# Experts with 96 numbered slots each, packed into 12 passes of 128 slots

## The chip, the cores and the metric

The kernel runs on one core of a Trainium2 chip. The metric is device time in microseconds (us), the median of the runs shown: 1235.19 us for the kernel before (three runs, 1234.54 to 1235.68). All data are float32 (one routing table is made of float16).

## The reference, cut to what matters

A two-layer decoder trunk processes 512 prompt tokens and 8 sample tokens (520 rows of 1024 channels). In both layers a mixer is followed by a mixture of experts, and only the latter changes:

```python
# moe_ffn(h, router_w, router_bias, w1, w3, w2): 16 experts, top 2, D_EXPERT = 256
scores = softmax(tok @ router_w); sel = scores + router_bias
# the best of 4 groups of 4 experts, and in it the best 2 experts -> eidx, gate
a = einsum('md,edf->mef', tok, w1); b = einsum('md,edf->mef', tok, w3)
g = silu(a) * b * combine[..., None]      # combine is zero for experts not chosen
out = einsum('mef,efd->md', g, w2)
```

Each row goes to 2 of 16 experts, so there are 1040 pairs of a row and an expert per layer, 65 per expert on average. The reference, run on its drawn inputs, fills the experts unevenly: in layer 0 the fullest have 145, 111 and 94 rows, in layer 1 they have 135, 106 and 88. Every other expert has fewer. An expert's weights are 3 MB: w1 and w3 (1024 x 256 each) and w2 (256 x 1024).

## The kernel before, in words

The kernel is written by hand, engine by engine: every engine has its own list of instructions, in the order of the code, and semaphores join them. Nothing else sets the order. Weight loads go through the queue of SyncE (SP), gathers and scatters of rows through that of GpSimd (POOL).

**Router** (`Router`). TensorE makes the logits; VectorE picks the experts. A matmul with a lower-triangular matrix gives each pair its rank in its expert. VectorE then writes, for each pair, a one-hot row of its slot (rank modulo 128) and a table of values by (part of 128 ranks, expert); ten float16 matmuls turn these into a table of which token sits in which slot of each pass (L1165).

**Passes** (`experts`). Each of the 16 experts gets one pass of 128 slots, whether or not they are filled. Step i on TensorE: the up matmuls of expert i (`up`, L1487: 8 blocks of 128 channels, each with 512 moving columns, w1 beside w3, against 128 stationary columns of rows), the transposes of the next expert's rows (`turn_x`, L1481), the down matmuls of expert i-1 (`down`, L1498: 2 halves by 2 blocks), and the transposes of the gated values (`turn_g`, L1492). ScalarE (silu, half of the copies) and VectorE (gate, the other half) empty PSUM. POOL gathers the rows four passes ahead and scatters the results. Four sets of weight buffers are in use; the load of expert i+4 waits until the down matmuls of expert i are done (`y_done`).

**Excess.** Ranks of 128 and more go through extra passes (`FurtherPasses`, `extra_passes`), one expert at a time, each a chain of transposes, up, gate, transposes and down, with nothing beside it. Their number is read from memory at run time. With the counts above there is one in each layer.

Where the text names a *shape* of a matmul, it means the part of TensorE's array that it uses: rows of the stationary operand by its columns, with a column position that follows from the output's partitions. Two places before the experts use fewer than 128 columns in a way that matters here. L325 (the input projection of the 8 sample tokens) does

```python
for j in range(4):
    last = pe.matmul(bank(k, u % 2)[32 * j:32 * j + NS, 0:P], tile_cols(kk, c // 3, t),
                     W[:, (c + 1) % 2, kk, j * P:(j + 1) * P], start=kk == 0, stop=kk == KT - 1)
```

so four matmuls, each of a 32-column group of its own, stand behind one another. L379 (the attention values) uses 64-column groups, but the heads of one batch are all even or all odd, so that successive matmuls use the same 64 columns. L828 and L829 (sample attention) use the same 32 columns in turn, one with 128 rows of the array, the other with 64 (35 filled).

Of the kernel before, what the change touches and what calls it, by code (L numbers as in the profile page):

```python
# [20 lines left out]
P = 128  # L21
# [16 lines left out]
MAX_EXTRA = 8  # L38
# [15 lines left out]
def constants():  # L54
# [35 lines left out]
    c["eidx"] = np.tile(np.arange(16, dtype=np.float32), (P, 1))  # L90
    c["mhalf"] = np.full((P, 1), -0.5, np.float32)
# [1004 lines left out]
class Router:  # L1096


    def __init__(self, k, st, l):
# [11 lines left out]
        self.beyond, self.part = sb("rank_beyond", [P, 6, 2 * NT]), sb("rank_part", [P, 5, 2 * NT])  # L1111
        self.val = sb("token_value", [P, 2, NT, NE])
        self.valr = sb("token_value_by_part", [P, 2 * NT, 5, NE], F16)
# [39 lines left out]
    def pe_tables(self, pe):  # L1153
        k = self.k

        pe.wait_ge(self.chosen, 1)
        flat = lambda x: x[:].rearrange("p t e -> p (t e)")
        pe.matmul(bank(k, 6)[:, 0:NT * NE], cst(k, "before"), flat(self.A), start=True, stop=False)
        pe.matmul(bank(k, 6)[:, 0:NT * NE], cst(k, "ones"), flat(self.C), start=False, stop=True)
        pe.matmul(bank(k, 6)[:, NT * NE:(NT + 1) * NE], cst(k, "ones"), self.tot[:], start=True, stop=True  # L1160
                  ).then_inc(self.ranked, 1)

        pe.wait_ge(self.slots, 1)
        for n in range(2 * NT):
            last = pe.matmul(bank(k, 7)[:, 256:256 + 5 * NE], self.SL[:, n], self.valr[:, n].rearrange("p r e -> p (r e)"),  # L1165
                             start=n == 0, stop=n == 2 * NT - 1)
        last.then_inc(self.tabled, 1)
# [5 lines left out]
    def dve(self, dve, ch):  # L1173
# [6 lines left out]
        dve.memset(self.beyond[:, 5], 0.0)  # L1180
# [57 lines left out]
        L(last)  # L1238

# [7 lines left out]
        for r in range(1, 5):  # L1247
            last = dve.tensor_scalar(self.beyond[:, r], rank, P * r - 0.5, None, ALU.is_gt)
        L(last)
        L(tt(self.part[:], self.beyond[:, 0:5], self.beyond[:, 1:6], ALU.subtract))  # L1250
        L(tt(self.valr[:], self.val[:].rearrange("p j t e -> p (j t) e").unsqueeze(2).to_broadcast([P, 2 * NT, 5, NE]),
             self.part[:].rearrange("p r n -> p n r").unsqueeze(3).to_broadcast([P, 2 * NT, 5, NE]), ALU.mult))
        L(dve.tensor_reduce(slot, self.beyond[:, 1:5].rearrange("p r n -> p n r"), AX, ALU.add))
        L(dve.scalar_tensor_tensor(out=slot, in0=slot, scalar=float(-P), in1=rank, op0=ALU.mult, op1=ALU.add))
# [3 lines left out]
        L(dve.tensor_copy(k.table[:], bank(k, 7)[:, 256:256 + 5 * NE]))  # L1258
        place(k, l, dve, ch, k.table[:, 0:NE], self.flag, 0).then_inc(self.ready, 1)
# [90 lines left out]
NW = 4  # L1350


def load_expert(k, sp, l, slot, e, done):

    A = k.A
    w13, w2 = (k.w13a, k.w2a) if slot < 2 else (k.w13b, k.w2b)
    slot %= 2
    sp.dma_start(w13[:, slot, :, 0:DE], A["moe_w1"][l, e].rearrange("(k p) f -> p k f", p=P)).then_inc(done, 16)
    sp.dma_start(w13[:, slot, :, DE:2 * DE], A["moe_w3"][l, e].rearrange("(k p) f -> p k f", p=P)).then_inc(done, 16)
    sp.dma_start(w2[:, slot], A["moe_w2"][l, e].rearrange("(k p) n -> p k n", p=P)).then_inc(done, 16)  # L1360


def first_experts(k, sp, l, e0, e1):

    for e in range(e0, e1):
        load_expert(k, sp, l, e, e, k.w_moe[l][e])


class FurtherPasses:


    def __init__(self, k, st, l):
# [4 lines left out]
        self.den = sb("weight_sum", [P, 2, NT])  # L1377
        self.T, self.flag = sb("table", [P, MAX_EXTRA]), sb("flags", [P, 2, MAX_EXTRA])

# [11 lines left out]
    def dve(self, dve, ch):  # L1391
        k, l, L, tt = self.k, self.l, ch.link, dve.tensor_tensor
        ex, cum = self.ex, self.cum
        for r in range(1, 5):
            last = dve.tensor_scalar(ex[:, 0, (r - 1) * NE:r * NE], k.counts[:], float(P * r), None, ALU.is_gt)
# [12 lines left out]
        L(dve.tensor_copy(self.xf[:, MAX_EXTRA:MAX_EXTRA + 1], cum[:, 4 * NE - 1:4 * NE]))  # L1408
        L(dve.tensor_copy(k.extras[l][:], self.xf[:]))
        L(tt(self.M[:], self.M[:], over_j(k.table[:, NE:5 * NE]), ALU.mult))  # L1410
        L(dve.tensor_reduce(self.T[:], self.M[:], AX, ALU.add))
        L(dve.memset(k.get[l][:, NE + MAX_EXTRA:NE + MAX_EXTRA + 1], 8192))
        return place(k, l, dve, ch, self.T[:], self.flag, NE)


def experts(k, st, l):
# [12 lines left out]

    (e_w, e_got, e_put, e_columns, e_x_turned, e_x_kept, e_h, e_silu, e_g, e_g_turned, e_gT, e_y, e_y_kept) = (  # L1430
        sem("e_" + n) for n in ("w", "got", "put", "columns", "x_turned", "x_kept", "h_done", "silu_done", "g_ready",
                                "g_turned", "gT_kept", "y_done", "y_kept"))
    pass_sem = sem("carried")
    w_in = k.w_moe[l]
    w13 = lambda s: (k.w13a, k.w13b)[s // 2][:, s % 2]
    w2 = lambda s: (k.w2a, k.w2b)[s // 2][:, s % 2]
    further, further_ready = FurtherPasses(k, st, l), sem("further_ready")
    block = st.enter_context(nc.Block())

    def extra_passes(engine, body):  # L1440

        engine.wait_ge(further_ready, 1)
        n = engine.value_load(k.extras[l][0:1, MAX_EXTRA:MAX_EXTRA + 1], min_val=0, max_val=MAX_EXTRA)
# [5 lines left out]
    def _(sp):  # L1449
        for i in range(NW):  # L1450
            sp.wait_ge(got[i], 16)
        for e in range(k.n_ahead[l], NW):
            load_expert(k, sp, l, e, e, w_in[e])
        with sp.Fori(1, NE // NW) as q:
            for c in range(NW):
                rows = [A[n][l, bass.ds(4 * q + c, 1)].rearrange("o (k p) f -> p (o k) f", p=P)
                        for n in ("moe_w1", "moe_w3", "moe_w2")]
                b, s = (k.w13a, k.w13b)[c // 2], c % 2
                sp.wait_ge(y_done, 4 * q + (c - 3))
                sp.dma_start(b[:, s, :, 0:DE], rows[0]).then_inc(w_in[c], 16)  # L1460
                sp.dma_start(b[:, s, :, DE:2 * DE], rows[1]).then_inc(w_in[c], 16)
                sp.dma_start(w2(c), rows[2]).then_inc(w_in[c], 16)
        sp.wait_ge(y_done, NE - 3)

        def body(j):
            e = sp.value_load(k.extras[l][0:1, bass.ds(j, 1)], min_val=0, max_val=NE - 1)
            rows = [A[n][l, bass.ds(e, 1)].rearrange("o (k p) f -> p (o k) f", p=P)
                    for n in ("moe_w1", "moe_w3", "moe_w2")]
            sp.wait_ge(e_y, j)
            sp.dma_start(k.w13a[:, 0, :, 0:DE], rows[0]).then_inc(e_w, 16)  # L1470
            sp.dma_start(k.w13a[:, 0, :, DE:2 * DE], rows[1]).then_inc(e_w, 16)
            sp.dma_start(w2(0), rows[2]).then_inc(e_w, 16)
        extra_passes(sp, body)

    @block.tensor
    def _(pe):
        ident = cst(k, "ident")

        def turn_x(slot):
            for kk in range(KT):  # L1480
                last = pe.transpose(bank(k, kk // 4)[:, (kk % 4) * P:(kk % 4 + 1) * P],  # L1481
                                    XG[:, slot, kk * P:(kk + 1) * P], ident)
            return last

        def up(slot, b):
            for kk in range(KT):
                last = pe.matmul(bank(k, 2 + b), XT[:, kk], w13(slot)[:, kk], start=kk == 0, stop=kk == KT - 1)  # L1487
            return last

        def turn_g():  # L1490
            for f in range(2):
                last = pe.transpose(bank(k, 4)[:, f * P:(f + 1) * P], G[:, f * P:(f + 1) * P], ident)  # L1492
            return last

        def down(slot):
            for hh in range(2):
                for f in range(2):
                    last = pe.matmul(bank(k, 5 + hh), GT[:, f], w2(slot)[:, f, 512 * hh:512 * hh + 512],  # L1498
                                     start=f == 0, stop=f == 1)
            return last  # L1500

        def step(q, c):

            i = 4 * q + c
            pe.wait_ge(x_kept, 2 * (i + 1))
            pe.wait_ge(w_in[c % 4], 48 * (q + c // 4 + 1))
            if not isinstance(i, int) or i >= 2:
                pe.wait_ge(g_ready, i - 1)
            up(c % 4, c % 2).then_inc(h_done, 1)
            if c < NE - 1:  # L1510
                pe.wait_ge(got[(c + 1) % NW], 16 * (q + (c + 1) // NW + 1))
                turn_x((c + 1) % NW).then_inc(x_turned, 1)
            if not isinstance(i, int) or i >= 1:
                pe.wait_ge(gT_kept, i)
                if not isinstance(i, int) or i >= 2:
                    pe.wait_ge(y_kept, 2 * (i - 1))
                down((c - 1) % 4).then_inc(y_done, 1)
            pe.wait_ge(g_ready, i + 1)
            turn_g().then_inc(g_turned, 1)
# [3 lines left out]
        for c in range(3):  # L1523
            step(0, c)
        with pe.Fori(0, 3) as q:
            for c in range(3, 7):
                step(q, c)
        step(0, NE - 1)
        pe.wait_ge(gT_kept, NE)
        pe.wait_ge(y_kept, 2 * (NE - 1))  # L1530
        down((NE - 1) % 4).then_inc(y_done, 1)

        def body(j):
            pe.wait_ge(e_got, 16 * j + 16)
            turn_x(0).then_inc(e_x_turned, 1)
            pe.wait_ge(e_x_kept, 2 * j + 2)
            pe.wait_ge(e_w, 48 * j + 48)
            up(0, 0).then_inc(e_h, 1)
            pe.wait_ge(e_g, j + 1)
            turn_g().then_inc(e_g_turned, 1)  # L1540
            pe.wait_ge(e_gT, j + 1)
            down(0).then_inc(e_y, 1)
# [566 lines left out]
```

## Time and profile before

| | |
|---|---|
| median of 3 runs | 1235.19 us |
| profiled execution: its own time | 1238.57 us |
| span of its instructions | 1236.6 us |
| TensorE busy | 1006.5 us (81%) |
| VectorE / POOL / ScalarE busy | 481.4 / 291.2 / 195.6 us |
| mean granted TensorE clock | 0.868 |
| layer 0: first transposes of the experts to the last down matmul | 616.2 to 820.0 us |
| layer 1: the same | 974.2 to 1177.9 us |

The experts take a third of the span. The table is read from the timeline of TensorE: a row there gives the start and the length of a run of like instructions, and the distance from one start to the next is what it costs the engine. A float32 matmul of the code stands in the trace as two instructions (8 up matmuls are 16 rows), and the length of a row holds some time in which the next one already runs.

### The profile page before, as it was taken

Reading aid. Unit: us, or ns where it says so; the run is one execution under the profiler, and the core shown is the slowest. Engines: PE = TensorE matmul, PEld = TensorE weight load, DVE = VectorE, ACT = ScalarE, POOL = GpSimd, SP = SyncE. Lnnn points to the kernel's source line nnn. Section 1 sums busy time; section 2 is a strip of 40 time slices with the busy share of each in tenths; the row PEclk is TensorE's granted clock in tenths of the full one; section 3 lists DMA queues with packets and bytes.
Section 4 is the critical chain, followed back from the end, with each engine's and each line's share of the span. In section 5 each row is a group of like instructions: output and inputs, shape, how many; then the busy total and the mean of one; then the engine's idle time right before and its main releaser. Section 6 shows DMA issues by size and latency. Waiting matters only on the chain. (4 is left out here: it accounts for less than half of the span.)

```text
span 1236.6 us, 11346 instructions
## 1 busy us (share of the span) xinstructions
PE 1006.5 (81%) x3860; PEld 594.8 (48%) x3860; DVE 481.4 (39%) x1010; ACT 195.6 (16%) x452; POOL 291.2 (24%) x372
## 2 busy tenths in 40 slices
PE   6999999999999657997299999944965599999810
PEld 5644577777777412315244444413844244444400
DVE  0033333433212587587632111119286611211147
ACT  2101112212302411002011111122111011111121
POOL 0033022302121022245112122113282112121114
PEclk8999999999999856897599999985575699999955
DMA  6333558448531282347189999529650158998341
GB/s 246 127 111 121 197 179 297 178 156 282 193 124 36 86 296 88 106 120 242 50 283 313 323 330 317 199 79 307 197 211 36 34 198 304 322 339 289 115 171 71
DMA packets 123878, 237.10 MB, mean 192 GB/s; under 512 B 13335, under 2 KB 84559, under 8 KB 123174
## 3 DMA queue, kind: packets, MB, share of 16 engines
q1 hardware_dynamic: 111830, 214.46, 50.6%
q0 software_dynamic: 12000, 22.03, 4.9%
q8 instruction: 27, 0.44, 0.2%
q14 instruction: 21, 0.17, 0.0%
HBM read 226.79 MB, written 67.69 MB: 238 GB/s over the span
## 5 line engine op out<-in xcount | busy, mean ns | idle before, releaser
L330 PE MATMUL banks<-expert_w_a,xT 128*128 128x512 f32 x576 | 257.4, 601 | 1.2 <-ACT glu_gate L471 1.2
L330 PEld LDWEIGHTS banks<-expert_w_a,xT 128*128 128x128 f32 x576 | 152.5, 270 | 88.1 <-issue 47.1
L1487 PE MATMUL banks<-expert_w_a,moe_rowsT 128*128 128x512 f32 x288 | 132.4, 614 | 4.2 <-DVE moe_rowsT L1600 4.2
L1487 PE MATMUL banks<-expert_w_b,moe_rowsT 128*128 128x512 f32 x256 | 112.5, 592 | 0.0
L1682 POOL DMA_INDIRECT results<-moe_results,moe_put_column x34 | 34.4, 1011 | 299.2 <-DVE moe_results L1609 282.6
L1603 DVE TENSOR_TENSOR moe_gated<-moe_silu,banks 128x256 f32<-128x256 f32 x34 | 14.3, 422 | 216.9 <-ACT moe_silu L1551 216.9
L513 DVE TENSOR_TENSOR qk_rows<-banks,b_in_chunk 128x512 f32<-128x512 f32 x24 | 16.6, 692 | 199.4 <-PE banks L330 129.6
L1487 PEld LDWEIGHTS banks<-expert_w_a,moe_rowsT 128*128 128x128 f32 x288 | 55.3, 197 | 69.4 <-issue 66.2
L1487 PEld LDWEIGHTS banks<-expert_w_b,moe_rowsT 128*128 128x128 f32 x256 | 47.4, 190 | 53.6 <-issue 53.6
L595 POOL TENSOR_TENSOR rope_parts<-qk_rows,constants 128x128 f32<-128x128 f32 x24 | 19.0, 790 | 206.4 <-DVE qk_rows L513 206.4
L1498 PE MATMUL banks<-expert_w_a,moe_gatedT 128*128 128x512 f32 x144 | 65.0, 594 | 1.0 <-DVE moe_gatedT L1606 1.0
L444 ACT ACTIVATE probs<-scores,neg_max 128x128 f32<-128x128 f32 (+1 forms) x96 | 40.0, 418 | 147.3 <-DVE neg_max L531 147.3
L1609 DVE COPY moe_results<-banks 128x512 f32<-128x512 f32 x34 | 23.5, 692 | 98.2 <-PE banks L1498 98.2
L1498 PE MATMUL banks<-expert_w_b,moe_gatedT 128*128 128x512 f32 x128 | 57.8, 594 | 1.8 <-DVE moe_gatedT L1606 1.8
L1481 PE MATMUL banks<-constants,moe_rows 128*128 128x128 f32 x272 | 37.1, 282 | 17.3 <-DMA moe_rows<-rows,moe_get_column 17.3
L1481 PEld LDWEIGHTS banks<-constants,moe_rows 128*128 128x128 f32 x272 | 33.2, 146 | 34.6 <-DMA moe_rows<-rows,moe_get_column 17.7
L1551 ACT ACTIVATE moe_silu<-banks 128x256 f32<-128x256 f32 x34 | 13.1, 385 | 228.6 <-PE banks L1487 228.6
L795 PE MATMUL banks<-expert_w_a,mixT 128*128 128x512 f32 x96 | 46.8, 650 | 0.4 <-ACT mixT L853 0.4
L556 DVE SCALAR_TENSOR_TENSOR convT<-gluT,conv_taps,convT 128x512 f32<-128x512 f32 x60 | 45.2, 794 | 0.0
L1677 POOL DMA_INDIRECT moe_rows<-rows,moe_get_column x36 | 37.3, 1037 | 28.9 <-POOL moe_get_column L1671 23.9
L1498 PEld LDWEIGHTS banks<-expert_w_a,moe_gatedT 128*128 128x128 f32 x144 | 25.9, 190 | 27.3 <-issue 25.8
L782 PE MATMUL banks<-exp_sumsT,constants 8*128 8x512 f32 x24 | 21.9, 1083 | 18.8 <-DVE exp_sumsT L900 18.8
(277 smaller groups left out, 1383.6 us busy)
## 6 DMA issues: line engine op xcount, KB each, us to landing
expert_w_a<-in_moe_w SPq DMA_DIRECT2D x54, 1024.0 KB, 10.4
expert_w_b<-in_moe_w SPq DMA_DIRECT2D x48, 1024.0 KB, 10.6
expert_w_a<-in_w_in SPq DMA_DIRECT2D x10, 2048.0 KB, 8.4
out_s_attn<-in_cache_attn_w SPq DMA_DIRECT2D x8, 2044.0 KB, 18.2
expert_w_a<-in_cache_attn_w SPq DMA_DIRECT2D x32, 256.0 KB
join_results<-results SPq DMA_DIRECT2D x16, 512.0 KB
q_broadcast<-sample_q SPq DMA_DIRECT2D x8, 512.0 KB
rows<-h SPq DMA_DIRECT2D x8, 512.0 KB
```

The source lines that it names most:

```text
L330: last = pe.matmul(bank(k, u % 2), tile_cols(kk, c // 3, t), W[:, (c + 1) % 2, kk], start=kk == 0, stop=kk == KT - 1)
L444: last = act.activation(PR[:, i % 2, cols], S[:, i % 2, cols], ACT.Exp, bias=k.nm[:, g, t, h:h + 1], scale=SCALE, accum_out=k.sums[:, g, t ...
L556: last = dve.scalar_tensor_tensor(out=dst, in0=src, scalar=k.taps[:, cc, w:w + 1], in1=dst, op0=ALU.mult, op1=ALU.add)
L595: pool.tensor_tensor(rope[0:R, 0], x, cs, ALU.mult)
L782: pe.matmul(bank(k, g), cst(k, "sel", NH)[:, j * P:(j + 1) * P], lT[:, g], start=True, stop=True).then_inc(f_spread, 1)
L795: last = pe.matmul(bank(k, 3 + 2 * (t % 2) + hh), k.mixT[:, kk, t * P:(t + 1) * P], k.wo[kk // 4][:, kk % 4, 512 * hh:512 * hh + 512], sta ...
L1481: last = pe.transpose(bank(k, kk // 4)[:, (kk % 4) * P:(kk % 4 + 1) * P], XG[:, slot, kk * P:(kk + 1) * P], ident)
L1487: last = pe.matmul(bank(k, 2 + b), XT[:, kk], w13(slot)[:, kk], start=kk == 0, stop=kk == KT - 1)
L1498: last = pe.matmul(bank(k, 5 + hh), GT[:, f], w2(slot)[:, f, 512 * hh:512 * hh + 512], start=f == 0, stop=f == 1)
L1609: return dve.tensor_copy(Y[:, slot, 512:1024], bank(k, 6))
L1677: pool.indirect_dma_start(out=XG[:, slot], out_offset=None, in_=k.h_scr[l], in_offset=bass.IndirectOffsetOnAxis(ap=gi[:, slot:slot + 1], a ...
L1682: pool.indirect_dma_start(out=k.y_scr[l], out_offset=bass.IndirectOffsetOnAxis(ap=pi[:, slot:slot + 1], axis=0), in_=Y[:, slot], in_offset ...
```

## The change

Each expert gets 96 numbered slots: expert e owns slots 96e to 96e+95, and the 1536 slots are cut into 12 passes of 128. A pass holds pieces of two experts, and each piece is multiplied by its own expert's weights in the columns of the array that are its slots. Pieces are 64 columns where they start at a multiple of 64, else 32. In every three passes the pieces are 64+32+32, 64+64 and 32+32+64. Ranks of 96 and more go through further passes of one expert each (128 columns), which run in pairs.

```diff
+CAP = 96
+NP = CAP * NE // P          # 12 passes
-MAX_EXTRA = 8
+MAX_EXTRA = 10
...
+    def pieces(i):
+        a = P * i
+        while a < P * i + P:
+            e, o = a // CAP, a % P
+            n = min(CAP * (e + 1) - a, 32 if o % 64 else 64)
+            yield e, o, n
+            a += n
...
+        def up_rows(kk, slot, b, rows):
+            out = bank(k, 2 + b)[rows].rearrange("p (w f) -> p w f", w=2)
+            return pe.matmul(out, XT[:, kk, rows], w13(slot)[:, :, kk], start=kk == 0, stop=kk == KT - 1)
...
-            up(c % 4, c % 2).then_inc(h_done, 1)
+            for e in starting(i):
+                pe.wait_ge(w_up[e % NW], 32 * (e // NW + 1))
+            for kk in range(KT):
+                for e, o, n in pieces(i):
+                    last = up_rows(kk, e % NW, i % 2, slice(o, o + n))
+            last.then_inc(h_done, 1)
```

The down matmuls are cut in the same way. The loads are split: w1 and w3 of expert e+4 wait for the up matmuls of the last pass of e (`h_done`), w2 for its down matmuls (`y_done`); a partition now takes 2 neighbouring rows of w1 or w3 (2 KB in one piece, was 1 KB) and 8 KB of w2 (was 4 KB). The transposes therefore read every second channel.

```diff
+        for i in range(NP):
+            for e in ending(i):
+                if e + NW < NE:
+                    sp.wait_ge(h_done, i + 1)
+                    load_up(k, sp, l, e % NW, slice(e + NW, e + NW + 1), w_up[e % NW])
+            for e in ending(i - 1):
+                if e + NW < NE:
+                    sp.wait_ge(y_done, i)
+                    load_down(k, sp, l, e % NW, slice(e + NW, e + NW + 1), w_down[e % NW])
...
-                last = pe.transpose(bank(k, kk // 4)[:, (kk % 4) * P:(kk % 4 + 1) * P],
-                                    XG[:, slot, kk * P:(kk + 1) * P], ident)
+                x = XG[:, slot].rearrange("p (b q c) -> p b c q", b=KT // 2, c=2)[:, kk // 2, kk % 2]
+                last = pe.transpose(bank(k, kk // 4)[:, (kk % 4) * P:(kk % 4 + 1) * P], x, ident)
...
         def body(j):                                   # further passes on TensorE, two at a time
+            i = 2 * j + NP
+            for c in range(2):
...
+                turn_x(c).then_inc(x_turned, 1)
...
+                    last = up_rows(kk, c, c, slice(0, P))
+            for c in range(2):
...
+                turn_g().then_inc(g_turned, 1)
...
+                        last = down_rows(hh, f, c, slice(0, P))
+                last.then_inc(y_done, 1)
```

The router works out numbered slots in place of ranks and marks 12 passes in place of 5 parts (new steps before and after the wait for the ranks). The loops over the passes are written out in full on all engines.

On TensorE the first pass of an expert layer and the beginning of its second read so before (the size is stationary columns by moving columns; `moe_rowsT` are the turned rows):

```order
L1481 MATMUL banks<-constants,moe_rows 128x128 x8
L1487 MATMUL banks<-expert_w_a,moe_rowsT 128x512 x8
L1481 MATMUL banks<-constants,moe_rows 128x128 x8
L1492 MATMUL banks<-constants,moe_gated 128x128 x2
L1487 MATMUL banks<-expert_w_a,moe_rowsT 128x512 x8
```

The same place now, from the last two blocks of the first pass on:

```order
L1537 MATMUL banks<-expert_w_a,moe_rowsT 64x512
L1537 MATMUL banks<-expert_w_a,moe_rowsT 32x512 x2
L1537 MATMUL banks<-expert_w_a,moe_rowsT 64x512
L1537 MATMUL banks<-expert_w_a,moe_rowsT 32x512 x2
L1532 MATMUL banks<-constants,moe_rows 128x128 x8
L1542 MATMUL banks<-constants,moe_gated 128x128 x2
L1537 MATMUL banks<-expert_w_a,moe_rowsT 64x512
L1537 MATMUL banks<-expert_w_b,moe_rowsT 64x512
```

One matmul of 128 columns per block has become one of 64 and two of 32 columns in the first pass, and two of 64 columns in the second; in the first pass the shape changes twice in every block.

The extra pass on TensorE before, at the end of an expert layer:

```order
L1481 MATMUL banks<-constants,moe_rows 128x128 x8
L1536 ISA
L1537 ISA
L1487 MATMUL banks<-expert_w_a,moe_rowsT 128x512 x8
L1539 REGISTER_ALU
L1492 MATMUL banks<-constants,moe_gated 128x128 x2
L1498 MATMUL banks<-expert_w_a,moe_gatedT 128x512 x4
```

And the pair of further passes that stands there now:

```order
L1532 MATMUL banks<-constants,moe_rows 128x128 x8
L1590 REGISTER_ALU
L1591 ISA
L1592 REGISTER_ALU
L1537 MATMUL banks<-expert_w_a,moe_rowsT 128x512 x8
L1588 ISA
L1532 MATMUL banks<-constants,moe_rows 128x128 x8
L1590 REGISTER_ALU
L1537 MATMUL banks<-expert_w_a,moe_rowsT 128x512 x8
L1542 MATMUL banks<-constants,moe_gated 128x128 x2
L1602 REGISTER_ALU
L1546 MATMUL banks<-expert_w_a,moe_gatedT 128x512 x4
```

Two up parts follow each other before the first gated values are turned; one more pair of transposes and down matmuls follows behind these rows.

## Rows read from the trace of the kernel before

**Rows 1.** The page: its head, TensorE's busy time and granted clock in 40 slices.

```profile
span 1236.6 us, 11346 instructions
PE   6999999999999657997299999944965599999810
PEclk8999999999999856897599999985575699999955
```

**Rows 2.** Stretches: us; PE, PEld, DVE, ACT, POOL busy; granted clock, DMA share, GB/s.

```profile
533.50:548.80 15.30, 15.30 (x33) 1.52 (x32) 13.87 (x18) 0.00 (x0) 9.10 (x4) 1.00 0.34 105
629.60:641.50 11.90, 11.69 (x34) 5.63 (x35) 2.02 (x4) 1.44 (x3) 0.00 (x0) 1.00 0.95 335
664.50:801.50 137.00, 136.10 (x403) 65.87 (x401) 25.78 (x49) 18.70 (x36) 26.98 (x44) 1.00 0.86 297
```

**Rows 3.** Timeline of TensorE, one step: start, us, line, out<-in, shape, count.

```profile
664.52 7.03 PE L1487 MATMUL banks<-expert_w_a,moe_rowsT 128*128 128x512 f32 x16
671.39 1.04 PE L1481 MATMUL banks<-constants,moe_rows 128*128 128x128 f32 x8
672.27 3.60 PE L1498 MATMUL banks<-expert_w_b,moe_gatedT 128*128 128x512 f32 x8
675.70 0.38 PE L1492 MATMUL banks<-constants,moe_gated 128*128 128x128 f32 x2
675.92 7.03 PE L1487 MATMUL banks<-expert_w_a,moe_rowsT 128*128 128x512 f32 x16
```

**Rows 4.** Timeline of TensorE, the beginning of layer 0's passes.

```profile
616.22 1.97 PE L1481 MATMUL banks<-constants,moe_rows 128*128 128x128 f32 x8 [8.53 <-DMA moe_rows<-rows,moe_get_column]
618.97 9.61 PE L1487 MATMUL banks<-expert_w_a,moe_rowsT 128*128 128x512 f32 x16 [0.78 <-DVE moe_rowsT L1600]
```

**Rows 5.** Timeline of TensorE, attention: L325, L367 and L379 beside full shapes.

```profile
142.26 1.94 PE L325 MATMUL banks<-expert_w_a,xT 128*8 128x128 f32 x64
144.12 0.71 PE L354 MATMUL banks<-kT,qT 64*128 64x128 f32 x4
145.43 0.41 PE L367 MATMUL banks<-constants,probs 128*128 128x128 f32 x2 [0.60 <-ACT probsT L459]
145.77 0.65 PE L379 MATMUL banks<-probsT,expert_w_a 128*64 128x128 f32 x4
146.35 0.82 PE L330 MATMUL banks<-expert_w_a,xT 128*128 128x512 f32 x1
```

**Rows 6.** Timeline of TensorE, sample attention: shapes that alternate.

```profile
533.52 1.02 PE L828 MATMUL banks<-q_broadcast,sample_rows 128*8 128x512 f32 x2
534.48 1.02 PE L829 MATMUL banks<-q_broadcast_last,sample_rows 35*8 35x512 f32 x2
535.43 1.02 PE L828 MATMUL banks<-q_broadcast,sample_rows 128*8 128x512 f32 x2
```

**Rows 7.** Timeline of TensorE, the last main pass and the extra pass of layer 0.

```profile
801.47 3.70 PE L1498 MATMUL banks<-expert_w_b,moe_gatedT 128*128 128x512 f32 x8 [0.90 <-DVE moe_gatedT L1606]
805.01 1.04 PE L1481 MATMUL banks<-constants,moe_rows 128*128 128x128 f32 x8
807.29 7.13 PE L1487 MATMUL banks<-expert_w_a,moe_rowsT 128*128 128x512 f32 x16 [1.25 <-DVE moe_rowsT L1600]
815.35 0.44 PE L1492 MATMUL banks<-constants,moe_gated 128*128 128x128 f32 x2 [0.93 <-DVE moe_gated L1603]
816.30 3.70 PE L1498 MATMUL banks<-expert_w_a,moe_gatedT 128*128 128x512 f32 x8 [0.52 <-DVE moe_gatedT L1606]
```

**Rows 8.** Timeline of VectorE, router: before and after the wait for the ranks.

```profile
601.97 0.24 DVE L1243 TENSOR_TENSOR route_tmp<-route_one_hot,banks 128x80 f32<-128x80 f32 x1 [0.22 <-PE banks L1160]
603.14 0.39 DVE L1248 TENSOR_SCALAR route_rank_beyond<-route_rank 128x10 f32<-128x10 f32 x4
603.81 0.99 DVE L1251 TENSOR_TENSOR oute_token_value_by_part<-route_token_value,route_rank_part 128x800 f16<-128x800 f32 x1
605.30 1.49 DVE L1255 TENSOR_TENSOR route_slot_one_hot<-constants,route_rank 128x1280 f16<-128x1280 f32 x1
```

More of the change, by code:

```diff
@@ L90, in constants @@
     c["eidx"] = np.tile(np.arange(16, dtype=np.float32), (P, 1))
+    c["first_slot"] = np.tile(CAP * np.arange(16, dtype=np.float32), (P, 1))
+    c["pass_start"] = np.tile(P * np.arange(1, NP, dtype=np.float32) - 0.5, (P, 1))
     c["mhalf"] = np.full((P, 1), -0.5, np.float32)
@@ L1377, in __init__ @@
         self.den = sb("weight_sum", [P, 2, NT])
+        self.pair = sb("pairs", [P, MAX_EXTRA // 2])
         self.T, self.flag = sb("table", [P, MAX_EXTRA]), sb("flags", [P, 2, MAX_EXTRA])
@@ L1451, in _ @@
             sp.wait_ge(got[i], 16)
[L1452 to L1463, printed above, removed]
-        def body(j):
[L1466 to L1473, printed above, removed]
+        first_experts(k, sp, l, k.n_ahead[l], NW)
+        for i in range(NP):
[7 more added lines that the diff above has]
+                    load_down(k, sp, l, e % NW, slice(e + NW, e + NW + 1), w_down[e % NW])
+        def body(j):
+            expert = []
+            for c in range(2):
+                e = sp.value_load(k.extras[l][0:1, bass.ds(2 * j + c, 1)], min_val=0, max_val=NE - 1)
+                expert.append(bass.ds(e, 1))
+                sp.wait_ge(h_done, 2 * j + (NP + c - 1))
+                load_up(k, sp, l, c, expert[c], w_up[c])
+            for c in range(2):
+                sp.wait_ge(y_done, 2 * j + (NP + c - 1))
+                load_down(k, sp, l, c, expert[c], w_down[c])
+        further_pairs(sp, body)
     @block.tensor
@@ L1493, in turn_g, with down_rows, down @@
-            return last
-        def down(slot):
+                g = G[:].rearrange("p (q c) -> p c q", c=2)[:, f]
+                last = pe.transpose(bank(k, 4)[:, f * P:(f + 1) * P], g, ident)
+            return last
+        def down_rows(hh, f, slot, rows):
+            return pe.matmul(bank(k, 5 + hh)[rows], GT[:, f, rows], w2(slot)[:, f, 512 * hh:512 * hh + 512],
+                             start=f == 0, stop=f == 1)
+        def down(i):
+            for e in starting(i):
+                pe.wait_ge(w_down[e % NW], 16 * (e // NW + 1))
@@ L1496, in down @@
             for hh in range(2):
                 for f in range(2):
-                    last = pe.matmul(bank(k, 5 + hh), GT[:, f], w2(slot)[:, f, 512 * hh:512 * hh + 512],
-                                     start=f == 0, stop=f == 1)
-            return last
-        def step(q, c):
-            i = 4 * q + c
+                    for e, o, n in pieces(i):
+                        last = down_rows(hh, f, e % NW, slice(o, o + n))
+            return last
+        pe.wait_ge(got[0], 16)
+        turn_x(0).then_inc(x_turned, 1)
@@ L1505, in step @@
+        for i in range(NP):
             pe.wait_ge(x_kept, 2 * (i + 1))
-            pe.wait_ge(w_in[c % 4], 48 * (q + c // 4 + 1))
-            if not isinstance(i, int) or i >= 2:
+            for e in starting(i):
+                pe.wait_ge(w_up[e % NW], 32 * (e // NW + 1))
+            if i >= 2:
                 pe.wait_ge(g_ready, i - 1)
-            up(c % 4, c % 2).then_inc(h_done, 1)
-            if c < NE - 1:
-                pe.wait_ge(got[(c + 1) % NW], 16 * (q + (c + 1) // NW + 1))
-                turn_x((c + 1) % NW).then_inc(x_turned, 1)
@@ L1516, in step @@
                     pe.wait_ge(y_kept, 2 * (i - 1))
-                down((c - 1) % 4).then_inc(y_done, 1)
+                down(i - 1).then_inc(y_done, 1)
             pe.wait_ge(g_ready, i + 1)
             turn_g().then_inc(g_turned, 1)
-        pe.wait_ge(got[0], 16)
-        turn_x(0).then_inc(x_turned, 1)
[L1523 to L1529, printed above, removed]
@@ L1530, in _ @@
-        pe.wait_ge(y_kept, 2 * (NE - 1))
-        down((NE - 1) % 4).then_inc(y_done, 1)
-        def body(j):
[L1534 to L1542, printed above, removed]
-        extra_passes(pe, body)
+        pe.wait_ge(gT_kept, NP)
@@ new lines, in _ @@
+        pe.wait_ge(y_kept, 2 * (NP - 1))
+        down(NP - 1).then_inc(y_done, 1)
+        def body(j):
+            i = 2 * j + NP
+            for c in range(2):
+                pe.wait_ge(got[c], 16 * j + uses(NP + c))
+                pe.wait_ge(x_kept, 2 * (i + c))
+                turn_x(c).then_inc(x_turned, 1)
+                pe.wait_ge(x_kept, 2 * (i + c) + 2)
+                pe.wait_ge(w_up[c], 32 * j + 32 * (NE // NW + 1))
+                pe.wait_ge(g_ready, i + (c - 1))
+                for kk in range(KT):
+                    last = up_rows(kk, c, c, slice(0, P))
+                last.then_inc(h_done, 1)
+            for c in range(2):
+                pe.wait_ge(g_ready, i + (c + 1))
+                pe.wait_ge(gT_kept, i + c)
+                turn_g().then_inc(g_turned, 1)
+                pe.wait_ge(gT_kept, i + (c + 1))
+                pe.wait_ge(y_kept, 2 * (i + c))
+                pe.wait_ge(w_down[c], 16 * j + 16 * (NE // NW + 1))
+                for hh in range(2):
+                    for f in range(2):
+                        last = down_rows(hh, f, c, slice(0, P))
+                last.then_inc(y_done, 1)
@@ L1545, in _ @@
+        further_pairs(pe, body)
     @block.scalar
@@ L1566, in step @@
+        act.wait_ge(x_turned, 1)
+        keep_x().then_inc(x_kept, 1)
+        for i in range(NP):
             act.wait_ge(h_done, i + 1)
-            if not isinstance(i, int) or i >= 1:
+            if i >= 1:
                 act.wait_ge(g_ready, i)
-            silu(c % 2).then_inc(silu_done, 1)
-            if c < NE - 1:
+            silu(i % 2).then_inc(silu_done, 1)
+            if i + 1 < NP:
                 act.wait_ge(x_turned, i + 2)
                 keep_x().then_inc(x_kept, 1)
-            if not isinstance(i, int) or i >= 1:
-                keep_last_y(q, c)
@@ L1595, in _ @@
-        extra_passes(act, body)
+            if i >= 1:
+                keep_last_y(i)
+        keep_last_y(NP)
+        def body(j):
+            i = 2 * j + NP
+            for c in range(2):
+                act.wait_ge(x_turned, i + (c + 1))
+                keep_x().then_inc(x_kept, 1)
+                act.wait_ge(h_done, i + (c + 1))
+                act.wait_ge(g_ready, i + c)
+                silu(c).then_inc(silu_done, 1)
+            for c in range(2):
+                act.wait_ge(y_done, i + (c + 1))
+                act.wait_ge(put[c], 16 * j + puts(c))
+                keep_y(c).then_inc(y_kept, 1)
@@ L1691, in _ @@
             gather(i, got[i])
-        def step(q, c):
-            i = NW * q + c
-            if not isinstance(i, int) or i + NW <= NE:
-                hold(x_turned, i + 1)
-                take_get(bass.ds(i + NW, 1), c, fetches)
-                hold(fetches, i + 1)
-                gather(c, e_got if isinstance(i, int) and i + NW == NE else got[c])
-            if not isinstance(i, int) or i >= NW:
-                hold(put[c], 16 * q)
-            take_put(bass.ds(i, 1), c, stores)
-            hold(stores, i + 1)
-            hold(y_kept, 2 * i + 2)
+        for i in range(NP):
+            c = i % NW
+            if i + NW == NP:
+                pool.wait_ge(further_ready, 1)
+            if i + NW < NP + 2:
+                pool.wait_ge(x_turned, i + 1)
+                take_get(slice(i + NW, i + NW + 1), c, fetches)
+                pool.wait_ge(fetches, i + 1)
+                gather(c, got[c])
+            if i >= NW:
+                pool.wait_ge(put[c], uses(i) - 16)
+            take_put(slice(i, i + 1), c, stores)
+            pool.wait_ge(stores, i + 1)
+            pool.wait_ge(y_kept, 2 * i + 2)
@@ L1732, in _ @@
-        extra_passes(pool, body)
+            pool.wait_ge(put[c], puts(c))
+        for c in range(2):
+            pool.wait_ge(got[c], uses(NP + c))
+        def body(j):
+            i = 2 * j + NP
+            for c in range(2):
+                hold(x_turned, i + (c + 1))
+                take_get(bass.ds(2 * j + (NP + 2 + c), 1), c, more_columns)
+                take_put(bass.ds(2 * j + (NP + c), 1), c, more_columns)
+                hold(more_columns, 4 * j + (2 * c + 2))
+                gather(c, got[c])
+            for c in range(2):
+                hold(y_kept, 2 * i + (2 * c + 2))
+                scatter(c, put[c])
+            for c in range(2):
+                hold(put[c], 16 * j + (puts(c) + 16))
+                hold(got[c], 16 * j + (uses(NP + c) + 16))
@@ L1736 @@
+        further_pairs(pool, body)
 class Combine:
```

240 lines of the change are left out of this document (114 added, 126 removed).

## The prediction

> **What bounds the kernel now.** I read the page's slices first: in the two stretches of the experts TensorE is busy in every slice and the granted clock is at full speed [rows 1]. The table by stretch, which I read next, has TensorE busy for 136.10 of 137.00 us in the middle of layer 0, at clock 1.00 (2.4 GHz), with the DMA engines at 0.86; the highest DMA rate of its stretches is 335 GB/s, at share 0.95 [rows 2]. So the experts are bound by TensorE, and DMA is a close second. The timeline gives the step. From start to start the up part costs 671.39-664.52 = 6.87 us, the eight transposes 0.88, the down part 3.43, and turning the gated values 0.22 (the next step's up part begins at 675.92): 11.40 us in all [rows 3]. The 16 up instructions make 0.429 us each, so a block (one float32 matmul with 512 moving columns, two instructions) costs 0.86 us. From the first transposes at 616.22 to the transposes of the extra pass at 805.01 a layer takes 188.8 us [rows 4, 7], which is 16 steps (182.4) and 6.4 us of beginning and end; up to the end of its last down matmul at 820.0 there follow 15.0 us of extra pass [rows 7]. Layer 1 has the same lengths.
>
> **The change part by part.**
>
> *The passes.* There are 12 steps in place of 16. Of an old step's 12 blocks (8 up, 4 down), each becomes two or three matmuls that stream the same 512 columns through a part of the array. What they cost depends on whether parts run side by side.
>
> Parts of one shape in columns of their own do: the 64 instructions of L325 go in turn to four groups of 32 columns, and from their start to the next line they take 144.12-142.26 = 1.86 us, 0.029 us each [rows 5]. A full-width instruction of 128 moving columns costs 0.88/8 = 0.11 us [rows 3]; four run in the time of one. The four of L379, which share their 64 columns, take 146.35-145.77 = 0.58 us, 0.145 each [rows 5]: there is no such gain in the same columns. I take this for 64+64 too, so a block of a uniform pass stays at 0.86 us.
>
> Parts of different shapes are another matter. L828 and L829 alternate between two shapes, two instructions each, and come 0.955 us apart [rows 6]. Two instructions cost 0.86, so a change of shape costs 0.095. The last up to first L379 agrees: 145.77-145.43 = 0.34 us for two transposes of 0.11, 0.12 too much; and of L379's 0.58 us, 0.44 are the four instructions, 0.10 the change at the end and about 0.05 the first load of 64 columns [rows 5]. In a mixed pass every block is 64, then 32+32, so the shape changes twice in a block, and every row of the trace has the old shape finish before the new one starts. These rows share columns between the two shapes, 64 and 32+32 do not, so no row shows this case itself. The bounds are 0.86 us (side by side) and 2 x 0.86 + 2 x 0.095 + 2 x 0.05 = 2.01 us (one after the other, the loads not hidden). I take 2.01, because the price of a change of shape is in every row that has one.
>
> A rule speaks for that, and so against this change. The Trainium skill, TensorEngine Tiling (Array Packing), Key Properties, has that tiles of one mode work independently, but that changing the mode, not only the tile, drains TensorE. It counts 128x64 and 128x32 as two modes. By this rule a mixed block is 2.01 us; by the same page's independence alone it would be 0.86. The traced 0.095 us per change agrees with a drain; that 64 and 32 columns exclude each other no row here shows.
>
> A mixed step is then 12 x 2.01 + 0.88 + 0.22 + about 0.4 for the two ways back to full width (0.10 and a first load of 0.11 each) = 25.6 us; a uniform one 12 x 0.86 + 1.10 + 0.7 for four changes = 12.1. Eight mixed and four uniform steps and the old 6.4 us make 204.8 + 48.4 + 6.4 = 259.6 us in place of 188.8: +70.8 per layer.
>
> *The further passes.* By the counts of the reference two experts in each layer have more than 96 rows, and one has more than 128. So one extra pass becomes one pair. Of the old one, the transposes and copies are 2.28 us, up 6.87, silu, gate and turning 2.1, down 3.6 [rows 7]. In the pair the second expert's transposes and copies (0.88+1.3), its up (6.87), a second turning with the copy of results ahead of it on VectorE (1.6) and its down (3.6) come on top; the first gate lies under the second up part (-1.2), and one more scatter follows (1.0). +14.0.
>
> *The router.* On VectorE five short steps go ahead of the wait for the ranks, whose idle is 0.22 us; from such a step to the next it is 0.27 us [rows 8], so +1.1. Behind it, from 603.14 to 605.30 were 2.16 us; now there are thirteen steps, most at 0.2 and two at 0.3 and 0.85: 3.7, so +1.5. +2.6 per layer, on the path, since TensorE waits for the slots.
>
> *Cost nothing.* Loads: three steps need 12.6 MB in 2 x 25.6 + 12.1 = 63 us, 200 GB/s against 335 [rows 2]. SP waits for `h_done` and then `y_done` with later loads queued behind; the tightest, w1 and w3 of e5, is issued when the second pass's up part ends and needed after the third's, with 16 us of it between for 2 MB (6.3 us). If TensorE became faster this cover would go first (first rival). Gathers, scatters, copies and gates are as before with longer steps to lie in. The larger tables of the further passes on VectorE (10 in place of 8) lie under a first up part that grows from 9.6 to 19 us [rows 4]. The transposes read every second channel as stationary operand; no row shows such a load. The bounds are 0 and a doubling (0.11 us each for 10 per pass, 14 passes: +15 per layer); I take 0, because the next instruction's time is what shows in the rows and not the load's.
>
> *The sum.* 70.8 + 14.0 + 2.6 = 87.4 us per layer, 174.8 for both. On the profiled execution, 1238.6 us (span 1236.6), this is 1413; the median of the runs lies 3.4 us lower: **1410 us**. If a change between 64 and 32+32 cost no time, but the two still took turns, a mixed block were 1.72 and the time 56 us lower, 1354; with the doubled loads it is 1441. Own range: 1345 to 1460.
>
> **The rivals.**
>
> *Side by side (faster).* If 64 and 32+32 run together, all blocks cost 0.86 us and a step 12.1, 145 + 6 = 151 us for the passes. Then DMA sets the pace: three steps move 12.6 MB of weights and by [rows 2] (297 GB/s for 11.40 us, 3.39 MB per step) about 0.9 MB more, 40.4 us at 335 GB/s against 36.3. In layer 0 fourteen experts come after 620 us, 47 MB, 141 us, and the last pass behind them: about 169 us, -20; in layer 1, with four experts loaded ahead, about 163, -26. With +33.2 for pairs and routers it is -13: 1222 us. For it: different columns, and L325's independence. Against it: the price in [rows 5, 6] at every change. The place is the mixed block, the price lies between 0.86 and 2.01, and it decides at (188.8 - 6.4 - 16.6 - 48.4 - 8 x 1.5)/96 = 1.10 us per block: below this the change is a gain.
>
> *No overlap at all (slower still).* If 512 float32 columns for each of two or three parts were more than the array is fed with, parts of one shape too would take turns: uniform block 1.72, mixed 2.8. Four steps at 22.5 and eight at 35.5 make 380 us, +191 per layer: about 1650 us. Against it: L325 with four parts at once, though with 128 moving columns.
>
> *It doesn't do what it says*: only if the counts gave more pairs; a second pair costs some 28 us per layer. The counts are fixed by the inputs, and the two extra passes in the old trace agree with them.
>
> **How the numbers follow.** The likeliest case (taking turns at the traced price) has a chance of 0.80, side by side 0.13, no overlap 0.04, the rest 0.03. A difference of 0.2% (2.5 us) is about what a measurement of this kernel tells from none. Faster: 0.12 (nearly all of side by side, whose gain DMA may eat); same 0.02; slower 0.86. The range is the likeliest case's own with its bounds, 1345 to 1460; it leaves out the two rivals and the tails, 0.2 in all.
>
> **What would show it.** In the timeline after, a mixed up part (16 instructions of 64 columns, 32 of 32) should take 16 us, with 64 and 32+32 never starting within the same 0.8 us; a uniform one 7 us. At 7 us for both, side by side holds, and the DMA share should be above 0.9. The pairs should take 29 us, and the clock should stay at 1.00, as in the stretch of L828 and L829, where TensorE changes shape all the time [rows 2]. The prediction is wrong if mixed up parts are well below 13 us, or if uniform ones are above 9.

## The result, and the profile after

The median of four runs is **1402.55 us** (1402.39 to 1403.27) against 1235.34 before (four runs): ratio 1.136, interval 1.134 to 1.138. The forecast was 1410 us, slower. The profiled execution took 1402.66 us; its span is 1400.9, 164.3 more than before. One run of the last experiment and one run of the kernel before beside it had a lower granted clock (0.84 in place of 0.87) and took some 2.5% longer; they are left out of the figures below.

The head of the page, with TensorE's busy time and granted clock in 40 slices:

```profile
span 1400.9 us, 12370 instructions
PE   6999999999983799549999999639537999999920
PEclk9999999999995599559999999956757999999975
```

Both stretches of the experts are longer than in [rows 1]; but for the slices at their ends, TensorE is busy 90% or more in each slice, at clock 0.9 or more. Two stretches of layer 0 (columns as in [rows 2]):

```profile
619.50:638.10 18.60, 18.55 (x49) 2.93 (x49) 7.89 (x28) 1.19 (x1) 1.50 (x2) 0.85 0.94 352
656.60:719.60 63.00, 63.00 (x223) 15.35 (x222) 6.40 (x13) 4.66 (x10) 7.38 (x12) 1.00 0.62 227
```

The first one is the first mixed up part of the layer, at clock 0.85; DMA moves 352 GB/s there, more than the 335 of [rows 2]. The second one is three steps, two mixed and one uniform. TensorE has no gap in 63.00 us and runs at clock 1.00, and DMA has gone down to 0.62 and 227 GB/s, from 0.86 and 297 [rows 2]. TensorE waits for nothing here: its own matmuls fill the time. The timeline of TensorE shows which (start, us, line, out<-in, stationary and moving size, count; a row of a mixed part holds all of its pieces and names the size of one of them):

```profile
640.10 0.64 PE L1537 MATMUL banks<-expert_w_a,moe_rowsT 128*64 128x512 f32 x1 [0.42 <-DVE moe_rowsT L1658]
640.11 0.64 PE L1537 MATMUL banks<-expert_w_b,moe_rowsT 128*64 128x512 f32 x1
...
647.12 1.23 PE L1532 MATMUL banks<-constants,moe_rows 128*128 128x128 f32 x8
648.27 8.01 PE L1546 MATMUL banks<-expert_w_a,moe_gatedT 128*64 128x512 f32 x24
656.21 0.50 PE L1542 MATMUL banks<-constants,moe_gated 128*128 128x128 f32 x2
656.65 15.95 PE L1537 MATMUL banks<-expert_w_b,moe_rowsT 128*32 128x512 f32 x48
672.53 1.22 PE L1532 MATMUL banks<-constants,moe_rows 128*128 128x128 f32 x8
673.68 0.64 PE L1546 MATMUL banks<-expert_w_a,moe_gatedT 128*64 128x512 f32 x1
```

A uniform up part (64+64) goes from 640.10 to 647.12, 7.02 us, and its two streams start 0.01 us apart. A mixed one goes from 656.65 to 672.53, 15.88 us. The groups of the two up parts by shape (count, then busy time and mean ns of one), first the mixed part, then the uniform one:

```profile
L1537 PE MATMUL banks<-expert_w_b,moe_rowsT 128*64 128x512 f32 x16 | 8.6, 618 | 0.0
L1537 PE MATMUL banks<-expert_w_b,moe_rowsT 128*32 128x512 f32 x32 | 8.4, 605 | 0.0
...
L1537 PE MATMUL banks<-expert_w_a,moe_rowsT 128*64 128x512 f32 x16 | 7.1, 595 | 0.4 <-DVE moe_rowsT L1658 0.4
L1537 PE MATMUL banks<-expert_w_b,moe_rowsT 128*64 128x512 f32 x16 | 7.1, 595 | 0.0
```

In the uniform part the busy times coincide: 7.1 and 7.1 lie within 7.0 us. In the mixed part they add up: 8.6 and 8.4 against 15.88. The weight loads of the same mixed part show the order (PEld is TensorE's load of a stationary operand; four loads are two 32-column pieces of two instructions each, two loads are the 64-column piece):

```profile
656.64 0.14 PEld L1537 LDWEIGHTS banks<-expert_w_b,moe_rowsT 128*32 128x32 f32 x4
657.63 0.19 PEld L1537 LDWEIGHTS banks<-expert_w_b,moe_rowsT 128*64 128x64 f32 x2 [0.84 <-issue]
658.63 0.14 PEld L1537 LDWEIGHTS banks<-expert_w_b,moe_rowsT 128*32 128x32 f32 x4 [0.81 <-issue]
```

From one shape to the next it is 0.99 and 1.00 us, a block's 0.86 and 0.13 to 0.14 more. Here pieces of one shape run together, and pieces of different shapes take turns.

The beginning and the end of layer 0's passes, and the pair (same columns):

```profile
616.78 1.99 PE L1532 MATMUL banks<-constants,moe_rows 128*128 128x128 f32 x8 [8.67 <-DMA moe_rows<-rows,moe_get_column]
...
874.10 1.23 PE L1532 MATMUL banks<-constants,moe_rows 128*128 128x128 f32 x8
...
898.35 3.70 PE L1546 MATMUL banks<-expert_w_a,moe_gatedT 128*128 128x512 f32 x8 [0.99 <-DVE moe_gatedT L1664]
```

From the first transposes at 616.78 to the pair at 874.10 are 257.3 us, where there were 188.8 [rows 4, 7]; the pair ends at 898.35 + 3.70 = 902.05, after 28.0 us, where the extra pass took 15.0 [rows 7]. Layer 1 has the same two lengths (1057.19 to 1314.51, and 28.0). So a layer costs 68.5 + 13.0 = 81.5 us more, both 163.0 of the 164.3.

### The profile page after: what moved, and what is told of

It is laid out like the page before. It is cut to its first block and busy times, and to the rows that moved or that the text cites. A ratio compares the mean times of both kernels' runs of the same rounds, so it can differ in the third digit from the quotient of the medians.

```text
span 1400.9 us, 12370 instructions
## 1 busy us (share of the span) xinstructions
PE 1165.7 (83%) x4616; PEld 550.6 (39%) x4616; DVE 476.2 (34%) x1008; ACT 186.3 (13%) x434; POOL 278.9 (20%) x352
## 5 line engine op out<-in xcount | busy, mean ns | idle before, releaser
L1537 PE MATMUL banks<-expert_w_a,moe_rowsT 128*64 128x512 f32 (+2 forms) x576 | 218.1, 618 | 5.9 <-DVE moe_rowsT L1658 5.8
L1537 PE MATMUL banks<-expert_w_b,moe_rowsT 128*64 128x512 f32 (+1 forms) x512 | 184.2, 605 | 0.0
L1737 POOL DMA_INDIRECT results<-moe_results,moe_put_column x28 | 28.4, 1014 | 477.4 <-DVE moe_results L1667 465.0
L1537 PEld LDWEIGHTS banks<-expert_w_a,moe_rowsT 128*64 128x64 f32 (+2 forms) x576 | 50.6, 131 | 158.4 <-issue 151.5
L1546 PE MATMUL banks<-expert_w_a,moe_gatedT 128*64 128x512 f32 (+2 forms) x288 | 108.0, 606 | 3.5 <-DVE moe_gatedT L1664 3.5
L1546 PE MATMUL banks<-expert_w_b,moe_gatedT 128*64 128x512 f32 (+1 forms) x256 | 93.2, 606 | 1.4 <-DVE moe_gatedT L1664 1.4
L1537 PEld LDWEIGHTS banks<-expert_w_b,moe_rowsT 128*64 128x64 f32 (+1 forms) x512 | 38.3, 122 | 100.1 <-issue 99.1
L1546 PEld LDWEIGHTS banks<-expert_w_a,moe_gatedT 128*64 128x64 f32 (+2 forms) x288 | 24.6, 129 | 68.1 <-issue 64.0
L1546 PEld LDWEIGHTS banks<-expert_w_b,moe_gatedT 128*64 128x64 f32 (+1 forms) x256 | 19.0, 121 | 53.4 <-issue 50.9
L1618 ACT COPY moe_results<-banks 128x512 f32<-128x512 f32 x28 | 16.4, 586 | 161.6 <-PE banks L1546 161.6
```

Of the source, the lines that this page charges most:

```text
L1537: return pe.matmul(out, XT[:, kk, rows], w13(slot)[:, :, kk], start=kk == 0, stop=kk == KT - 1)
L1546: return pe.matmul(bank(k, 5 + hh)[rows], GT[:, f, rows], w2(slot)[:, f, 512 * hh:512 * hh + 512], start=f == 0, stop=f == 1)
L1618: return act.copy(Y[:, slot, 0:512], bank(k, 5))
L1737: pool.indirect_dma_start(out=k.y_scr[l], out_offset=bass.IndirectOffsetOnAxis(ap=pi[:, slot:slot + 1], axis=0), in_=Y[:, slot], in_offset ...
```

## The experiments

The theory: a change between 64 and 32 columns makes the streams take turns and costs about 0.1 us besides. A rival: what costs is the number of pieces, or that several experts' weights are in the array at once. Two more things lay open: whether with all shapes alike the weight loads would set the pace, and what the transposes' stationary loads cost, which read every second channel. Each run is compared with the kernel before, run beside it on the same chip.

**All pieces of 32 columns.** Four pieces in every pass, all of one shape.

```diff
-            n = min(CAP * (e + 1) - a, 32 if o % 64 else 64)
+            n = 32
```

> All pieces are 32 columns wide, so every pass holds four parts of one shape. Theory (parts of one shape run side by side, parts of different shapes take turns, and each change costs about 0.1 us and a load): every up part takes 7.0 us as the uniform ones do in the changed kernel, a step 12.1 us; then the loads set the pace and the total is 1215 to 1235 us. Rival (the mixed pass is slow because three parts stream at once, whatever their shapes): four streams are slower still than three, up parts of 16 us or more, 1400 us or more.

Measured: 1192.21 us (1190.08 to 1196.45, 5 runs), ratio 0.965 [0.962, 0.967]: faster than both kernels. TensorE's timeline in layer 0:

```profile
647.95 7.07 PE L1537 MATMUL banks<-expert_w_b,moe_rowsT 128*32 128x512 f32 x64
654.95 1.23 PE L1532 MATMUL banks<-constants,moe_rows 128*128 128x128 f32 x8
656.11 0.62 PE L1546 MATMUL banks<-expert_w_a,moe_gatedT 128*32 128x512 f32 x2
...
659.68 0.50 PE L1542 MATMUL banks<-constants,moe_gated 128*128 128x128 f32 x2
660.11 7.07 PE L1537 MATMUL banks<-expert_w_a,moe_rowsT 128*32 128x512 f32 x64
```

64 instructions now take 654.95 - 647.95 = 7.00 us, as 32 or 16 of wider pieces did; the whole step is 660.11 - 647.95 = 12.16. More pieces cost nothing, and the rival falls. The time is below the expected range (1215 to 1235), and the stretches in the middle of each layer's passes say why:

```profile
640.00:760.00 120.00, 119.07 (x1040) 42.29 (x1036) 21.34 (x40) 15.61 (x30) 22.45 (x37) 1.00 1.01 382
980.00:1090.00 110.00, 110.00 (x962) 38.51 (x958) 19.35 (x37) 14.07 (x28) 22.13 (x36) 1.00 1.00 377
```

DMA moves 377 to 382 GB/s, not the 335 that I had taken for its limit, and in these stretches TensorE waits for almost nothing. The passes take 155.6 and 151.5 us (188.8 before), the pairs 28 (15). Most of what layer 0 has more is a wait of 3.56 us at its second pass, whose weights come late now that the first up part takes 8.3 us in place of 18.5:

```profile
618.12 1.99 PE L1532 MATMUL banks<-constants,moe_rows 128*128 128x128 f32 x8 [8.64 <-DMA moe_rows<-rows,moe_get_column]
...
634.39 1.07 PE L1537 MATMUL banks<-expert_w_a,moe_rowsT 128*32 128x512 f32 x2 [3.56 <-DMA expert_w_b<-in_moe_w]
...
773.67 1.22 PE L1532 MATMUL banks<-constants,moe_rows 128*128 128x128 f32 x8
```

**By shape.** Within a mixed pass, all blocks of one width first, then all of the other (the down part likewise). The work is the same; in an up part 14 of 16 changes of shape go.

```diff
-            for kk in range(KT):
-                for e, o, n in pieces(i):
-                    last = up_rows(kk, e % NW, i % 2, slice(o, o + n))
+            for size in sizes(i):
+                for kk in range(KT):
+                    for e, o, n in pieces(i):
+                        if n == size:
+                            last = up_rows(kk, e % NW, i % 2, slice(o, o + n))
```

> Same pieces as the changed kernel, but in a mixed pass all blocks of one width first, then all of the other. Theory (taking turns, price per change): the streams still take turns, but 14 of 16 changes of an up part and 6 of 8 of a down part go, at 0.145 us each with the first load: an up part 15.9 to 13.9 us, a down part 7.9 to 7.1, 2.9 us per mixed step, 46 us in all: 1357 us. Rival (too many streams at once): the same streams, no gain, 1402 us. Rival (shapes overlap where the order lets them): up part 7 to 8 us, about 1240 us.

Measured: 1359.3 us (1357.6 to 1359.95, 4 runs), ratio 1.101 [1.099, 1.104]. A mixed up part in TensorE's timeline:

```profile
650.96 14.07 PE L1540 MATMUL banks<-expert_w_b,moe_rowsT 128*32 128x512 f32 x48
664.97 1.22 PE L1535 MATMUL banks<-constants,moe_rows 128*128 128x128 f32 x8
```

It takes 664.97 - 650.96 = 14.01 us, twice a uniform one. The 14 changes were worth 15.88 - 14.01 = 1.87 us, 0.13 each, and the time of the whole is within 3 us of the 1357 expected. So of a mixed part's 8.9 us over a uniform one, 7.0 are the turns and 1.9 the changes.

**Two parts.** It leaves out the second 32-column piece of each mixed pass, so that one stream of 64 alternates with one of 32.

```diff
-            yield e, o, n
+            if o not in (32, 96):
+                yield e, o, n
```

> Leaves out the second 32-column piece of every mixed pass (one of three matmuls of a block, its slots are not computed). Theory (32+32 run side by side, the time is in the turns of 64 and 32): a mixed up part stays within 0.4 us of 15.9 us, total 1394 to 1403 us. Rival (time by number of streams): the block falls by a third, up part 10.6 us, total about 1275 us.

Measured: 1400.51 us (one run). A mixed up part:

```profile
655.01 15.90 PE L1538 MATMUL banks<-expert_w_b,moe_rowsT 128*32 128x512 f32 x32
670.83 1.22 PE L1533 MATMUL banks<-constants,moe_rows 128*128 128x128 f32 x8
```

A third of the instructions is gone and the part takes 15.82 us in place of 15.88. Two streams that differ in width are as slow as three; the number of pieces has no part in it. (The run is a single one, and the reading rests on its timeline.)

**All 32, with the loads of before.** As the first experiment, but weights in pieces of 1 and 4 KB and transposes of neighbouring channels, as in the kernel before.

```diff
-        src = k.A[name][l, e].rearrange("o (b p c) f -> p (o b) (c f)", p=P, c=2)
+        src = k.A[name][l, e].rearrange("o (k p) f -> p (o k) f", p=P)
...
-                x = XG[:, slot].rearrange("p (b q c) -> p b c q", b=KT // 2, c=2)[:, kk // 2, kk % 2]
+                x = XG[:, slot, kk * P:(kk + 1) * P]
```

> All pieces 32 columns wide, but the weights lie as in the kernel before (pieces of 1 KB for w1 and w3, 4 KB for w2) and the transposes read neighbouring channels. Theory (the loads' pieces set how fast the weights come: with small ones the highest rate seen was 335 GB/s, with the large ones 367 GB/s): three steps need 13.5 MB, 40.4 us at 335 GB/s against 36.5 us on TensorE, so the loads come late and TensorE waits; 1192 us becomes 1205 to 1225 us. Rival (all runs so far were bound by TensorE, the size of the pieces is hidden): no change, or some us less if the transposes that read every second channel were dear.

Measured: 1203.41 us (1197.95 to 1206.51, 4 runs), ratio 0.976 [0.971, 0.980], some 14 us above the first experiment by the ratios and just below the expected 1205 to 1225. The timeline of TensorE:

```profile
688.37 0.44 PE L1541 MATMUL banks<-constants,moe_gated 128*128 128x128 f32 x2
692.02 8.77 PE L1536 MATMUL banks<-expert_w_a,moe_rowsT 128*32 128x512 f32 x64 [3.21 <-DMA expert_w_a<-in_moe_w]
700.73 1.09 PE L1531 MATMUL banks<-constants,moe_rows 128*128 128x128 f32 x8
701.75 3.64 PE L1545 MATMUL banks<-expert_w_b,moe_gatedT 128*32 128x512 f32 x32
...
705.69 0.62 PE L1536 MATMUL banks<-expert_w_a,moe_rowsT 128*32 128x512 f32 x2
...
717.66 3.64 PE L1536 MATMUL banks<-expert_w_b,moe_rowsT 128*32 128x512 f32 x32
```

Where nothing is waited for, a step takes 717.66 - 705.69 = 11.97 us, 0.19 less than with the strided transposes: about 0.02 us for each of ten. But TensorE now waits for w1 and w3, four times and 11.7 us in all, and behind the wait of 3.21 us an up part takes 700.73 - 692.02 = 8.71 us at a granted clock of 0.80. The same stretches as above:

```profile
640.00:760.00 120.00, 112.53 (x986) 38.28 (x982) 19.46 (x37) 14.00 (x27) 23.28 (x38) 0.99 1.06 369
980.00:1090.00 110.00, 105.80 (x927) 34.93 (x920) 18.09 (x34) 13.41 (x26) 22.05 (x36) 0.98 1.05 366
```

The DMA engines are at 1.05 and 1.06 with 366 to 369 GB/s: more than the 335 of the expectation here too, yet with the faster step DMA sets the pace in these places. By the two traces the passes of both layers take 313.5 us against 307.0 of the first experiment, so the larger pieces are worth more than the stride costs. The traces hold 6.5 of the 14 us; where the rest lies was not found (the profiled executions, 1197.95 and 1196.45 us, are 1.5 apart).

**An empty pair.** The first experiment with one more pair of further passes per layer, which holds no rows.

```diff
+        L(dve.tensor_scalar(self.xf[:, MAX_EXTRA:MAX_EXTRA + 1], self.xf[:, MAX_EXTRA:MAX_EXTRA + 1], 1.0, None, ALU.add))
```

> All pieces 32 columns wide, and one more pair of further passes in each layer that holds no rows (its loads, matmuls and scatters run, nothing is written). Theory (a pair is a chain with nothing beside it, 27 to 28 us): plus 54 to 56 us, 1247 us. Rival (pairs overlap one another or the tail of the layer in part): plus 30 to 45 us. Rival (the second pair waits for its weights): plus 65 us or more.

Measured: 1243.80 us (1241.89 to 1247.84, 9 runs), ratio 1.007 [1.005, 1.009]. Against the first experiment's ratio that is 0.043, 53 us for two pairs, just below the expected 54 to 56. From one pair to the next in its timeline:

```profile
768.95 1.23 PE L1533 MATMUL banks<-constants,moe_rows 128*128 128x128 f32 x8
...
796.66 1.11 PE L1533 MATMUL banks<-constants,moe_rows 128*128 128x128 f32 x8
```

A pair takes 27.7 us. Of the 1192 us of the first experiment the excess ranks cost some 55, more than the whole gain over the kernel before (43).

## Why the prediction was right, point by point

- *Taking turns* (a mixed block 2.01 us). 15.88/8 = 1.985. This was the step without a row of its own, since in the rows of before the two shapes shared columns. Up to the runs it was a choice, not a reading. They show that disjoint columns do not help 64 beside 32: these take turns as two streams and as three. The Trainium skill, TensorEngine Tiling (Array Packing), Key Properties, says that changing the mode and not just the tile drains the engine; the trace agrees (the weight loads of the next shape start 0.81 to 0.84 us behind those of the last), and adds the price: 0.13 us for a change with its first load, where I had 0.095 + 0.05.
- *Uniform blocks side by side* (0.86). 7.02/8 = 0.88, and four pieces do it too (7.00/8). The reading of L325, four streams of 128 columns [rows 5], held for 512.
- *The passes* (+70.8 per layer). Measured +68.5. Three steps were to take 2 x 25.6 + 12.1 = 63.3 us and took 63.0; four times 63.0 leave 5.3 us for beginning and end, where 6.4 were taken over.
- *The pair* (+14.0). Measured +13.0 (28.0 against 15.0).
- *The router* (+2.6 per layer). It held. These rows on VectorE are the copy of the logits and the step behind which the new ones stand, in the kernel before and then in the changed one, and three later steps of the changed one:

```profile
590.64 0.23 DVE L1183 COPY route_logits<-banks 128x64 f32<-128x64 f32 x1 [3.81 <-PE banks L1149]
601.35 0.40 DVE L1237 TENSOR_TENSOR route_token_value<-route_one_hot,constants 128x80 f32<-128x80 f32 x2
...
588.58 0.23 DVE L1189 COPY route_logits<-banks 128x64 f32<-128x64 f32 x1 [3.81 <-PE banks L1155]
599.30 0.40 DVE L1243 TENSOR_TENSOR route_token_value<-route_one_hot,constants 128x80 f32<-128x80 f32 x2
601.03 0.24 DVE L1254 TENSOR_TENSOR route_tmp<-route_one_hot,banks 128x80 f32<-128x80 f32 x1
602.22 0.16 DVE L1259 TENSOR_SCALAR route_over_capacity<-route_rank 128x10 f32<-128x10 f32 x1
605.75 1.49 DVE L1276 TENSOR_TENSOR route_slot_one_hot<-constants,route_rank 128x1280 f16<-128x1280 f32 x1
```

  Ahead of the ranks it is 601.03 - 599.30 = 1.73 us against 601.97 - 601.35 = 0.62 [rows 8], +1.1; behind them 605.75 - 602.22 = 3.53 against 2.16, +1.4. From the copy of the logits to the first transposes on TensorE it is 616.78 - 588.58 = 28.20 us against 616.22 - 590.64 = 25.58 [rows 4], +2.6, and in layer 1 +2.5. The first transposes of layer 0 start only 0.6 us later because the copy of the logits starts 2.1 us earlier. No run ties that to the change: in the first three experiments, whose code is that of the changed kernel up to there, this copy starts at 589.98, 585.70 and 587.35.
- *The sum.* On the profiled execution it was 174.8 - 164.3 = 10.5 us too high: 4.6 from the passes, 2.0 from the pairs, and 3.8 from work outside the passes, pairs and routers, which was so much shorter in this execution. Why was not found; it is less than the 4.3 us by which the copy of the logits differs between the experiments.
- *Strided transposes* (taken as 0, bound +15 per layer). 0.19 us a step, 12 steps: about 2.3 us per layer. So the term was not nothing, but small. The eight transposes went from 0.88 [rows 3] to 1.15 us (672.53 to 673.68); in the fourth experiment, which has the changes of shape on either side and no stride, they take 701.75 - 700.73 = 1.02, so the 0.27 us are about half the changes and half the stride.
- *Loads cost nothing.* Held: DMA at 0.62 in the steps, no wait for weights.
- *The rival "side by side"*. No run shows it for 64 beside 32, but the first experiment reaches its step by another road, 12.16 us against 12.1. The time that the rival gave, 1222 us, was 30 too high for that. Its wrong term is the DMA limit: 335 GB/s was the highest rate in a stretch that I had read, not one that the engines had shown they could not pass.

What is not settled: the price of 0.13 us holds the wait for the old shape and the first load of the new one together, and no run parts them.

## What to carry to other kernels

Before packing two problems into one pass by columns, cut all pieces to one width: here four equal pieces made the change a gain of 3.5%, while 64+32+32 made it a loss of 13.6%, with the same rows and the same weights. Price a change of shape from any rows of the trace where shapes alternate, and do not count on other columns to hide it: here they did not. A cap that sends more work to a serial tail is to be priced with that tail (28 us for a pair against 12 for a pass), and the highest DMA rate of a trace that is bound elsewhere is a lower bound of what DMA can do.

## What the runs showed of the hardware that was not expected

- Four float32 streams of 512 moving columns run at once in four groups of 32 columns at full clock: 64 instructions in 7.00 us, 0.11 each, where a full-width one costs 0.43 [rows 3].
- A matmul can start before an instruction that stands ahead of it in the code; here both have one shape and different columns. At the end of layer 0's passes in the changed kernel the first down matmul (L1546) starts 0.47 us before the last instruction of the up part (L1537):

```profile
860.55 0.64 PE L1546 MATMUL banks<-expert_w_a,moe_gatedT 128*64 128x512 f32 x1
861.02 0.59 PE L1537 MATMUL banks<-expert_w_b,moe_rowsT 128*64 128x512 f32 x1
```

- The DMA engines moved 382 GB/s with weight pieces of 2 and 8 KB and 369 with pieces of 1 and 4 KB, at shares of 1.01 and 1.06, in the first and the fourth experiment (layer 0, 640 to 760 us, all transfers together).
